# Unread TensorE products behind the steps of the delta rule's chain in a two-layer decoder trunk

### What is the reference?

```python
def chunk_gated_delta_rule(q, k, v, g, beta):          # 4 heads, 512 tokens, chunks of C = 64
    ...
    L = jnp.where(strict, jnp.einsum('bhncd,bhnsd->bhncs', kb, k) * decay, 0.0)
    A = L + jnp.eye(C, dtype=jnp.float32)
    rhs = jnp.concatenate([v * beta[..., None], kb * jnp.exp(gc)[..., None]], axis=-1)
    sol = lax.linalg.triangular_solve(A, rhs, left_side=True, lower=True, unit_diagonal=True)
    u, w = sol[..., :dv], sol[..., dv:]
    ...
    def step(S, xs):
        qd, kd, ui, wi, ai, gl = xs
        v_new = ui - jnp.einsum('bhck,bhkv->bhcv', wi, S)
        o = jnp.einsum('bhck,bhkv->bhcv', qd, S) + jnp.einsum('bhcs,bhsv->bhcv', ai, v_new)
        S = S * jnp.exp(gl)[..., None, None] + jnp.einsum('bhck,bhcv->bhkv', kd, v_new)
        return S, o
```

### Which lines change?

Behind each of the steps 2 to 12 of each pass TensorE gets twelve matmuls of 256 columns, with fp32r operands that lie in SBUF (a slab of the output projection), into a half of PSUM bank 3 that nobody reads at that time: 11 bursts a pass, 44 a layer, 1056 matmuls in all. The burst stands ahead of the attention's half that belongs to an odd step. The mixer's start waits for the slab's split.

```diff
+FILL = 12
 ...
+                def fill():
+
+                    for i in range(FILL):
+                        nc.tensor.matmul(bank[3][:, 2 * P:T], whi[S_OUT % RING][:, 0, :],
+                                         whi[S_OUT % RING][:, 2:4, :], start=True, stop=True)
+
+                def delta_filled(t, s):
+                    delta(t, s)
+                    if 2 <= s <= 12:
+                        fill()
+
+                pe.wait_ge(s_slab_hi, S_OUT + 1)
                 pe.wait_ge(S["nat_copied"], 12)
-                mixer(delta, attend)
+                mixer(delta_filled, attend)
```

### What does the profiler show before the change?

The page is one execution under the profiler, slowest core; times in us unless marked ns, Lnnn a source line. Parts: engine busy times, 40 slices in busy tenths (PEclk is TensorE's granted clock), DMA queues, the critical chain, the costliest instruction groups (busy, mean ns, idle before and its releaser), DMA issues.

```text
span 4153.2 us, 60538 instructions
## 1 busy us (share of the span) xinstructions
PE 3668.9 (88%) x20002; PEld 3437.5 (83%) x20002; DVE 2809.7 (68%) x5900; ACT 1453.1 (35%) x2136; POOL 1335.5 (32%) x1052
## 2 busy tenths in 40 slices
PE   7966689999997998898899666899999979898987
PEld 5855579999997998898777555799999979888887
DVE  6244446889886787777562444478888868777774
ACT  4311123335674332233333111333357643332333
POOL 0000000214775446665000000011247744466650
PEclk9977779999998999999999676899999989999998
DMA  3200014446888999999321000144468889999991
GB/s 128 78 4 1 1 41 144 148 150 216 294 303 309 328 366 335 341 335 339 102 76 66 1 1 0 66 138 151 151 234 300 294 301 353 346 333 328 340 332 68
DMA packets 340506, 814.18 MB, mean 196 GB/s; under 512 B 25328, under 2 KB 189424, under 8 KB 336752
## 3 DMA queue, kind: packets, MB, share of 16 engines
q1 hardware_dynamic: 92592, 339.05, 23.0%
q0 software_dynamic: 73728, 268.47, 17.2%
q10 hardware_dynamic: 174016, 204.50, 14.8%
HBM read 709.16 MB, written 102.76 MB: 195 GB/s over the span
## 4 chain that ended last, share of the span: by engine, by line
PE 60%; DMA 18%; DVE 14%; issue 5%; DVEq 1%; POOL 1%; ACT 1%; ACTq 1%; SPq 0%; POOLq 0%; PEldq 0%
PE bank L368 15%; PE bank L369 14%; PE bank L370 14%; DMA gath<-slabs,rows_of 11%; PE bank L1100 4%; PE bank L938 3%; DMA g_sb<-gates_dram 3%; DMA gath<-u_rows,rows_of 2%; PE bank L391 1%; DVE acc L1656 1%; PE bank L415 1%; DVE wlo L365 1%; DVE act_w L1617 1%; DVE w_lo L1622 1%; PE bank L1020 1%
## 5 line engine op out<-in xcount | busy, mean ns | idle before, releaser
L365 DVE TENSOR_TENSOR wlo<-raw,whi 128x1024 fp32r<-128x1024 f32 x636 | 803.9, 1265 | 473.0 <-ACT whi L358 443.2
L368 PE MATMUL bank<-act_hi,whi 128*128 128x384 f32 (+1 forms) x3008 | 1082.4, 360 | 45.0 <-ACT hst L694 23.4
L369 PE MATMUL bank<-act_lo,whi 128*128 128x384 f32 (+1 forms) x3008 | 1068.3, 355 | 0.0
L370 PE MATMUL bank<-act_hi,wlo 128*128 128x384 f32 (+1 forms) x3008 | 1067.4, 355 | 0.0
L358 ACT ACTIVATE whi<-raw 128x1024 fp32r<-128x1024 f32 x636 | 673.7, 1060 | 522.9 <-PE bank L370 492.1
L368 PE MATMUL bank<-w_hi,whi 128*128 128x384 f32 x2048 | 713.4, 348 | 126.3 <-DVE w_lo L1622 126.0
L506 POOL TENSOR_TENSOR onehot<-onehot,cidx 128x800 f32<-128x800 f32 x56 | 123.9, 2243 | 1868.5 <-DVEq L1508 1868.5
L369 PE MATMUL bank<-w_lo,whi 128*128 128x384 f32 x2048 | 705.5, 344 | 0.0
L370 PE MATMUL bank<-w_hi,wlo 128*128 128x384 f32 x2048 | 704.5, 344 | 0.0
L368 PEld LDWEIGHTS bank<-act_hi,whi 128*128 128x128 f32 x3008 | 571.6, 190 | 92.7 <-ACT hst L694 24.1
L514 POOL DMA_INDIRECT gath<-slabs,rows_of x256 | 540.5, 2111 | 328.7 <-DVE acc L1656 277.6
(11 more groups left out here) (285 smaller groups left out, 3921.4 us busy)
## 6 DMA issues: line engine op xcount, KB each, us to landing
raw<-slabs SPq DMA_DIRECT2D x636, 512.0 KB, 3.7
hidden_dram<-hst ACTq DMA_DIRECT2D x256, 192.0 KB, 3.1
gates_dram<-stage ACTq DMA_DIRECT2D x24, 2048.0 KB, 7.5
h_sb<-hidden_dram ACTq DMA_DIRECT2D x64, 768.0 KB, 7.7
g_sb<-gates_dram ACTq DMA_DIRECT2D x64, 768.0 KB, 17.3
gath<-u_rows,rows_of POOLq DMA_INDIRECT x256, 7.3
gath<-slabs,rows_of POOLq DMA_INDIRECT x256, 8.7
res<-x_t SPq DMA_DIRECT2D x1, 2048.0 KB, 9.2
```

The lines of the kernel that those rows point to most:

```text
L365: nc.vector.tensor_tensor(wlo[k][:], raw[k][:], whi[k][:].bitcast(F32), ALU.subtract).then_inc(s_slab_lo, 1)
L368: nc.tensor.matmul(out, a_hi, b_hi, start=first, stop=False)
L369: nc.tensor.matmul(out, a_hi, b_lo, start=False, stop=False)
L370: return nc.tensor.matmul(out, a_lo, b_hi, start=False, stop=last)
```

### What were the times without the change?

| | |
|---|---|
| time, median of 3 runs | 4130.0 us (4121.21 to 4146.6) |
| profiled execution, own time | 4155.08 us |
| span of its trace | 4153.2 us |
| PE busy, share of the span | 3668.9 us (88%) |
| DVE busy | 2809.7 us (68%) |
| ACT busy | 1453.1 us (35%) |
| mean granted TensorE clock | 0.918 |

### Did it help?

The edit saved 1.2% of the run time.

The changed kernel takes 4080.9 us (median of 4 runs, 4077.92 to 4098.08) beside 4132.62 us for the kernel before (4 runs): a ratio of 0.9882, 95% interval 0.9841 to 0.9923, or 51.7 us less.

The account below looks back on a forecast made before the run. TensorE and VectorE working in turn, with TensorE slowed by its low clock, bound the mixer. Gains of 8.5 less a price of 4.1, some 4.4 us a pass, 35 us in all, gave 4095 us, range 4045 to 4155.

Parts of the forecast that it names:

- What bounds the mixer: In each layer's mixer passes TensorE and VectorE work in turn, neither with much slack; about 61 us per layer to be won.
- The price: Bursts that waits for DVE don't hide: two whole and two or three leftovers, some 4.1 us a pass, 33 us in all.
- The gain in steps 2 to 12: Clock stays at 2.4 GHz there; eight product records take 1.16 us instead of 2.08, about 6.4 us a pass.
- Step 13: State step behind the last burst, at 0.50 before; may begin at full clock and give another 0 to 4 us.
- Step 15 as before: State step 15 and the next pass's first two steps have no bursts and stay as they are.
- The other side: Bursts don't lift the clock, last 2.8 us and overrun most waits: 8 us a pass more, 4190 us; slower by over 1% 0.15.

### Why the forecast of a small gain was right, and which of its terms were off

The measured outcome is 51.7 us less (ratio 0.9882), inside the range of the forecast (4045 to 4155 us) and 14 us below its 4095 us; the forecast held a change within 1% for a little likelier than a gain of more. The mixer of each layer goes through four passes of 16 steps, TensorE's product and DVE's copy in turn; the bursts stand behind the steps 2 to 12, and the steps 12 to 15 carry the state. **The main cause: the bursts keep TensorE's clock up, so that its own products in the mixer take less time.** Between the same two instructions the granted clock of the first layer's mixer went from 0.72 to 0.84 of 2.4 GHz, with DVE's and ACT's busy time unchanged, and the two mixers became 23.4 and 27.5 us shorter, together 51.0 us. It is not that TensorE is kept occupied: with bursts of as many records but one column each it was busy 87% of the mixer, its clock was 0.61, and the kernel took 4237.71 us, 2.4% longer than before.

- **What bounds the mixer: right.** TensorE and DVE take turns, so a shorter product shortens the pass. "Neither has much slack" is said too strongly, as TensorE was busy 208.58 and DVE 142.09 of the first mixer's 314.85 us: it is the order that binds them, and the waits had room for most bursts. Eight product records went from 2.07 to 1.06 us where the clock rose.
- **The price, 4.1 us a pass: bursts a little longer than taken, the whole not measured by itself.** A burst was taken as 1.4 us, worked out from products of 512 columns every 0.223 us. It lasts 1.67 us at the high clock, and the next product starts 1.51 us behind its start (392.12 to 393.63). Right was which bursts have no wait to hide in: with the two ahead of the attention's scores left out, the kernel took 4063.17 us, and the two mixers were 21.6 us shorter, 2.7 us a pass for the two (2.1 in the first layer, 3.3 in the second), where the forecast had 2.8. Between the steps 3 and 13, where these bursts stood, it is 2.2 us a pass; the rest came from the clock behind them.
- **The gain in steps 2 to 12, 6.4 us a pass: the net agrees.** 6.4 less 4.1 is 2.3 us; from step 3 to step 13 the eight passes gained 20.5 us, 2.6 us each (1.84 us in the first layer's third). That there were 6.4 us to win is stated without its working. As the price is not measured whole, the gross gain is only bounded by this. In that third pass step 3 was still at the low clock (2.07 us): one burst behind step 2 did not raise it in time.
- **Step 13 was the mis-sized term.** The forecast gave it 0 to 4 us and put 2.1 into the sum, on the ground that it "may begin at full clock". In six of the eight passes it ran at full clock from start to end, and so did the attention's products and step 14 behind it: in the first layer's third pass 13.90 us became 9.32 us, 4.58 us less. Step 13 itself gave 3.00 of them, inside the forecast's 0 to 4; 1.58 came from the attention's products behind it (1.65 us became 0.94 us for the first six records), which the forecast left out. In the first pass of each layer the clock fell at the end of step 13, and the gain was 2.15 us. Over both mixers this stretch gave 31.9 of the 51.0 us, 4.0 us a pass, and that, more than anything else, is why the time came out at 4080.9 us and not at 4095. The stretch from step 3 to step 13 has the bursts in it and gave 20.5 us net; the larger part of the gain lies behind the last burst, where nothing is paid. How many of the bursts ahead of it that needs, no run shows.
- **Step 15 as before: right as a sum.** From step 15 to the end of the pass the eight passes took 89.9 us before and 91.4 us after. After the change step 15 takes 0.69 us a product in six of them (two records; a clock of 0.50 in the third pass), behind a wait of 2.56 us. With one burst more in that wait it began at the high clock (0.43 us in the third pass) in all eight passes, and the kernel took 4067.64 us. But the wait alone does not decide: with six products in a burst and none in that wait, step 15 began at 0.43 us behind the same 2.56 us in five of eight passes. What else decides stays open. A narrow product does not by itself bring the low clock in these stretches: step 13 consists of the same products at a clock of 1.00.
- **The other side, bursts that don't lift the clock: it did not happen here, but its price was put too low.** The forecast had 4190 us for it, with bursts of 2.8 us and 8 us a pass more. Those 8 us alone on 4130 us are 4194; with the 4.1 us a pass that it charged in any case its own terms give 4227. Bursts of one column in place of 256 came near that case, at 4237.71 us: in the third pass six of the eleven bursts took 2.37 to 2.72 us, and the clock of the first mixer sank to 0.61, below the 0.72 of the kernel before.
- **How many products a burst needs stays open.** With six in place of twelve the kernel took 4076.36 us, and the mixers were 17.2 us shorter; the clock of the first was 0.83, with short stretches at the low level. Of the 17.2 us, 7.1 lie from step 15 on, where no burst was changed. The medians of the kernels with bursts lie too close together, beside runs up to 30 us apart, to rank them.

The Trainium skill, page "TensorE: Matmul & The Clock Gate", section "HAM oscillation — how this bites in real kernels", describes this in a kernel that waits for DMA: TensorE falls back to half clock in the wait, and the next group of products starts cold. The traces agree in part, with waits for DVE in DMA's place: behind 3.64 us idle a group of eight records took 2.08 us, and 1.06 us where the clock was high; and step 15 of the first layer's third pass, at 0.69 us a product behind 2.56 us idle, took 0.43 us with a burst in that wait. As said above, the same wait did not always end in the low clock. The same page, section "What's actually happening", says that the gate is set by how busy TensorE has been. The profile's busy time alone does not order the mixers here: 87% busy, with one-column bursts, stood beside a clock of 0.61, and 81%, with bursts of 256 columns, beside 0.84. So what TensorE does while busy counts as well; whether width, type or data of the products makes the difference, no run shows.

### What carries over to other kernels?

Where TensorE alternates with another engine, look at the granted clock of that stretch before you look at the waits: a chain of short products behind waits can run its own work at half speed, and unread products in the waits can be cheaper than the slow clock (here twelve fp32r products of 256 columns). Put them where the wait is longer than the burst, or ahead of a long run of products that follows without a wait; leave them out where another engine waits for what stands next in TensorE's queue, which was worth 2.7 us a pass for two bursts, 2.2 of it in the steps where they had stood. A gain in one place is to be judged by the stretch behind the last burst too: here that held 31.9 of 51.0 us.

### What did the runs show of the hardware that was not expected?

One-column float32 products make TensorE look busy and leave it slow: the mixer with such bursts was busy 319.68 of 368.50 us at a clock of 0.61, below the 0.72 of the mixer without any. The state's products (64 columns) run at either clock: 0.43 us a product at 1.00 and 0.69 us at 0.50. Which of the two it is changes from pass to pass of one kernel: behind one and the same wait of 2.56 us the last state step began at 0.69 us in six of eight passes with twelve products in a burst, and at 0.43 us in five of eight with six. And the lengths of the mixers differ little between kernels with bursts of 256 columns (279.83 to 291.43 us in the first layer), although the number of burst products goes from 264 to 576 a layer.
